# The gated recurrence moved from the mixers' stage into the tail of the index stage

## The chip, the cores and the metric

The kernel runs on one core of one Trainium2 chip. Its time is the device time of one launch in microseconds (us), here the median of several runs. Inside the core, TensorE (PE, with its weight loads as PEld) multiplies, VectorE (DVE), ScalarE (ACT) and GpSimd (POOL) do elementwise work, and SyncE (SP) and ACT issue DMAs. Every engine takes its own instructions in the order in which they were written, and waits on semaphores for the others. TensorE's granted clock has two levels in these profiles, 1.2 and 2.4 GHz; the profile prints the granted share (0.50 and 1.00).

## The reference

One inference step of one hybrid layer over T = 1072 tokens (16 meta tokens, 1024 prompt frames, 32 frames of a running stream): a SwiGLU step, then sparse attention and a gated linear recurrence side by side, then another SwiGLU step. What matters here, cut down:

```python
def mixer_inputs(h, w_in, lb):
    aq, ak, av, iq, ik, iw, bq, bf, bi, bg, ga, gb = split(h @ w_in)     # 5448 columns
    logf = log(lbh + (1 - lbh) * sigmoid(bf)); kk = (1 - lbh) * sigmoid(-bf)
    rq = silu(bq); rv = bi                                               # 4 heads of 128

def hgrn2_block(S, q, k, v, logf):            # the recurrence, block after block
    b = cumsum(logf)
    A = q k^T weighted by exp(b_t - b_s), causal
    o = A v + (q * exp(b)) S
    S_new = S * exp(b_end) + (k * exp(b_end - b))^T v

def dsa_block(...):   # index scores, top 256 keys of each query, then softmax attention over them

def mixer_output(h, oa, orec, gates, ...):
    on = orec * rsqrt(mean(orec^2) + eps) * gn;  ob = on * silu(bg)
    mixed = (sigmoid(ga) * (oa @ wa) + sigmoid(gb) * (ob @ wb)) @ wo
```

## The kernel before

The program is a chain of stages with a barrier between two of them: a first SwiGLU stage (to 836 us), the index stage, the mixers' stage, and a back stage that multiplies by `wa`, `wb`, `wo` and runs the second SwiGLU.

**Index stage** (`index_and_project`, to the barrier at 1452 us). `Projection` computes `h @ w_in` in 43 tiles of 128 columns. A tile is three chunks of tokens (384, 384, 304), and a chunk is 24 matmuls (8 contraction tiles, three products of the hi/lo split) into one of four PSUM banks. For each tile SP loads the weights, ACT rounds them (`split_hi`), POOL takes the rest (`split_lo`), PE multiplies, and ACT drains each chunk (`drain`, with the activation in it). Tiles 0 to 4 give the index queries and keys; PE then computes the index scores, with nine chunks put between them; DVE sums the scores, then searches the threshold of the 256 best keys for every query in a loop of 31 rounds and writes the masks. The other tiles run through meanwhile, and go on after DVE's search has ended. What the next stage has no room for (`bi`, `bg`, `ga`, `gb`, 24 tiles) is drained to a buffer and sent to HBM (`c.spill`); the attention queries `aq` stay on chip.

**Mixers' stage** (`mixers`, 1452 to 1862 us). Attention is 80 units, one for each block of queries and each of 8 heads, in ten blocks: seven prompt blocks of 128 queries with 272, 400, 528, 656, 784, 912 and 1040 keys, then the sample block (32 queries, 288 keys), then the first prompt block (144 keys) and the meta block (16). Each unit has four parts: scores on PE ("S", L807 and L808), the peaks on DVE (L1784) and the exponential on ACT (L1644); the turn of the probabilities on PE ("T", L1521) and its copy on ACT (L1659, L1663); the product with the values on PE ("V", L1537). PE's order is S of unit n+2, T of n, V of n-1 (`LOOK = 2`); on ACT the exponential of n+2 stands ahead of the copy of n. "Q" makes the stack of queries of a block, "X" turns its output.

The recurrence runs in 14 blocks (13 of 80 tokens, one of 32) and has parts of its own: "g", the sums of logarithms of a head on DVE; "e", 32 quarters, each an exponential on ACT (L1688) and a product on DVE (L1826); then for every block "k" and "v" (turn keys and values on PE, L1569, copied by ACT, L1700), "a" (L1585, then masked on DVE), "o" (L1597 and L1598, then kept by DVE, L1857) and "u" (the state's update, L1578, added on DVE, L1847 and L1852). Last, "n" normalises a head: POOL squares (L1472), PE sums over the partitions with a matrix of ones (L1610), ACT takes the root (L1706), DVE the reciprocal and the product (L1863, L1865), POOL multiplies the gate (L1482). `pass_order` lays the recurrence's parts between those of attention, 1.22 times as dense, so that one order serves PE, ACT and DVE.

Of the kernel before, what the change touches and what calls it, by code (L numbers as in the profile page):

```python
# [22 lines left out]
P = 128  # L23
# [873 lines left out]
SPILLED = [(col, j, func) for col, m, func in ((C_BI, 4, ACT.Copy), (C_BG, 4, ACT.Silu), (C_GA, 8, ACT.Sigmoid),  # L897
                                               (C_GB, 8, ACT.Sigmoid)) for j in range(m)]
SP_BI, SP_BG, SP_GA, SP_GB = 0, 4, 8, 16


def index_and_project(c, block, dram, st, f, norm):
# [9 lines left out]
    tiles = [[(C_IQ + P * j, P, 0)] for j in range(4)] + [[(C_IK, P, 0)]]  # L912
    NI = len(tiles)
    tiles += [[(C_BF + P * j, P, 0)] for j in range(4)]
    tiles += [[(C_AQ + DH * j, DH, 0), (C_AQ + DH * (j + 4), DH, DH)] for j in range(4)]
    tiles += [[(C_AK, P, 0)], [(C_AV, P, 0)]]
    tiles += [[(C_BQ + P * j, P, 0)] for j in range(4)]
    NK = len(tiles)
    tiles += [[(col + P * j, P, 0)] for col, j, _ in SPILLED]
    NTL = len(tiles)  # L920
# [24 lines left out]
    k_hi, k_lo = c.k_hi, c.k_lo  # L945
    queries = QueryStack(c, "ix", c.q_stack, [(2 * j, 2 * j + 1) for j in range(4)])
# [6 lines left out]
    spilled = [sem(f"spilled{i}") for i in range(3)]  # L953
# [8 lines left out]
    index = {x[:3]: n for n, x in enumerate(units)}  # L962
    blocks = [(n, b, QB) for n, b in enumerate(range(1, NB))] + [(NB - 1, "s", DEC)]
# [6 lines left out]
    def _(sp):  # L970
# [17 lines left out]
        n_out = store_rows(sp, ki_tok, dram["new_kidx_p"], dram["new_kidx_s"], ki_out)  # L988
        for n in range(NI + 3, NTL):
            pr.load(sp, n)  # L990
        sp.wait_ge(ki_out, n_out)

    @block.gpsimd
    def _(pool):
        pr.split_lo(pool, 0)
        pr.split_lo(pool, 1)
        pr.split_lo(pool, 2)
        pr.split_lo(pool, 3)
        pool.iota(dist[:].bitcast(I32), [[-1, LP]], base=LP - P, channel_multiplier=1).then_inc(dist_set, 1)
        for n in range(4, NTL):  # L1000
            pr.split_lo(pool, n)

    @block.tensor
    def _(pe):
# [45 lines left out]
        for n in range(NI + EARLY // 3, NTL):  # L1050
            for i in range(3):
                pr.multiply(pe, n, i)

    @block.scalar
    def _(act):
# [31 lines left out]
        def drain(n, i):  # L1087
            m = n - NI
            if m < 4:
                pr.drain(act, n, i, c.y[:, m, :])  # L1090
            elif m < 8:
                pr.drain(act, n, i, c.aq[:, m - 4, :], scale=qscale[:, m - 4:m - 3])
            elif m < 10:
                pr.drain(act, n, i, c.ak if m == 8 else c.av)
            elif n < NK:
                pr.drain(act, n, i, c.rq[:, m - 10, :], ACT.Silu)
            else:
                m = n - NK
                pr.drain(act, n, i, c.y[:, 5 + m % 3, :], SPILLED[m][2])
# [24 lines left out]
        for i in range(3):
            act.wait_ge(spilled[i], 16 * len(range(i, len(SPILLED), 3)))

    @block.vector
    def _(dve):
# [59 lines left out]

        dve.wait_ge(dist_set, 1)
# [67 lines left out]
        for n, b, rows in blocks:  # L1257
# [16 lines left out]
            settled()  # L1274


LOOK = 2
PACE = 1.22


def pass_order(att_blocks, n_rec):
# [9 lines left out]
    att = [("Q", 0)] + [("S", n) for n in range(LOOK)]  # L1291
    for n in range(units + 1):
# [978 lines left out]
```

## Time and profile before

| | us |
|---|---|
| median of 3 runs (2942.11 to 2946.82) | 2945.52 |
| the profiled execution | 2947.6 |
| its span, first to last instruction | 2945.9 |
| index stage's last projection chunk drained | 1447.4 |
| barrier to the mixers' stage | 1452.0 |
| first instruction of the back stage | 1862.5 |

Over the span PE is busy 93%, DVE 46%, ACT 23%, POOL 16%, and the mean granted clock is 0.949. The stages differ: in the tail of the index stage PE is never idle and DVE does nothing, while in the mixers' stage PE, DVE and ACT share the work and TensorE's clock is often at its lower level. So the figures are to be read stage by stage, in the windows and timelines below.

### The profile page before, as it was taken

How to read it: one execution, taken by the hardware profiler on the slowest of the kernel's cores; microseconds unless marked ns; L12 is line 12 of the kernel's file. 1: busy time of each engine (PE TensorE's matmuls, PEld its weight loads, DVE VectorE, ACT ScalarE, POOL GpSimd, SP SyncE). 2: the span in 40 equal slices, each digit the busy share in tenths (PEclk: the TensorE clock that was granted, in tenths of full speed). 3: DMA queues.
4: the chain of work that ended last, by engine and by line, in shares of the span. 5: the costliest groups of instructions: out<-in, count | busy, mean ns of one | idle time of the engine just before them, and what ended most of it. 6: DMA issues, size and time to landing. Idle time of an engine off the chain costs nothing. (4 is left out here: it accounts for less than half of the span.)

```text
span 2945.9 us, 41396 instructions
## 1 busy us (share of the span) xinstructions
PE 2730.8 (93%) x16384; PEld 2628.7 (89%) x16384; DVE 1341.0 (46%) x2842; ACT 668.3 (23%) x1135; POOL 485.8 (16%) x175
## 2 busy tenths in 40 slices
PE   8999999999977999999779986799999999999996
PEld 7999999999967799999768974699799999999995
DVE  2333333333254689992165437455543333333335
ACT  3111111111143522221255533200421111111102
POOL 1122111111010011222100002111111111222212
PEclk9999999999988999999859987799999999999998
DMA  4111111111021011232200000522011111111101
GB/s 146 44 43 43 48 55 54 43 43 30 1 71 44 15 44 44 96 95 89 97 1 31 1 1 8 183 75 80 29 44 43 43 43 43 43 43 44 55 16 60
DMA packets 143708, 149.13 MB, mean 51 GB/s; under 512 B 19648, under 2 KB 130336, under 8 KB 143472
## 3 DMA queue, kind: packets, MB, share of 16 engines
q1 hardware_dynamic: 140144, 134.45, 14.8%
q10 hardware_dynamic: 3456, 13.17, 1.1%
q8 instruction: 76, 1.25, 0.2%
q14 instruction: 32, 0.26, 0.0%
HBM read 123.82 MB, written 23.79 MB: 50 GB/s over the span
## 5 line engine op out<-in xcount | busy, mean ns | idle before, releaser
L475 DVE TENSOR_TENSOR ffn_prod<-ffn_gate,ffn_psu 128x384 f32<-128x384 f32 x132 | 69.5, 527 | 799.9 <-ACT ffn_gate L385 793.6
L67 PE MATMUL ffn_psd<-ffn_hid_hi,ffn_dn_hi 128*128 128x384 f32 (+1 forms) x1056 | 353.9, 335 | 12.7 <-DVE y L500 10.9
L67 PE MATMUL ixp_ps<-h_hi,ixp_hi 128*128 128x384 f32 (+1 forms) x1032 | 339.9, 329 | 20.2 <-ACT y L877 11.5
L67 PE MATMUL ffn_psg<-h_hi,ffn_up_hi 128*128 128x384 f32 (+1 forms) x1056 | 346.4, 328 | 8.4 <-DVE ffn_up_lo L400 6.6
L500 DVE TENSOR_TENSOR y<-y,ffn_psd 128x384 f32<-128x384 f32 (+1 forms) x480 | 250.9, 526 | 217.2 <-PE ffn_psd L69 217.2
L385 ACT ACTIVATE ffn_gate<-ffn_psg 128x384 f32<-128x384 f32 x132 | 61.9, 469 | 1259.3 <-PE ffn_psu L69 1259.2
L67 PE MATMUL ffn_psu<-h_hi,ffn_up_hi 128*128 128x384 f32 (+1 forms) x1056 | 344.0, 326 | 0.0
L68 PE MATMUL ffn_psg<-h_lo,ffn_up_hi 128*128 128x384 f32 (+1 forms) x1056 | 343.9, 326 | 0.0
L69 PE MATMUL ffn_psd<-ffn_hid_hi,ffn_dn_lo 128*128 128x384 f32 (+1 forms) x1056 | 343.8, 326 | 0.0
L68 PE MATMUL ffn_psd<-ffn_hid_lo,ffn_dn_hi 128*128 128x384 f32 (+1 forms) x1056 | 343.7, 325 | 0.0
L69 PE MATMUL ffn_psg<-h_hi,ffn_up_lo 128*128 128x384 f32 (+1 forms) x1056 | 343.1, 325 | 0.0
L69 PE MATMUL ffn_psu<-h_hi,ffn_up_lo 128*128 128x384 f32 (+1 forms) x1056 | 343.0, 325 | 0.0
L68 PE MATMUL ffn_psu<-h_lo,ffn_up_hi 128*128 128x384 f32 (+1 forms) x1056 | 342.1, 324 | 0.0
L68 PE MATMUL ixp_ps<-h_lo,ixp_hi 128*128 128x384 f32 (+1 forms) x1032 | 337.9, 327 | 0.0
L69 PE MATMUL ixp_ps<-h_hi,ixp_lo 128*128 128x384 f32 (+1 forms) x1032 | 336.7, 326 | 0.0
L404 POOL TENSOR_TENSOR ffn_dn_lo<-ffn_dn_raw,ffn_dn_hi 128x2048 fp32r<-128x2048 f32 x22 | 101.8, 4627 | 912.5 <-ACT ffn_dn_hi L378 912.5
L400 POOL TENSOR_TENSOR ffn_up_lo<-ffn_up_raw,ffn_up_hi 128x2048 fp32r<-128x2048 f32 x42 | 194.7, 4637 | 331.6 <-ACT ffn_up_hi L372 331.6
L67 PEld LDWEIGHTS ffn_psd<-ffn_hid_hi,ffn_dn_hi 128*128 128x128 f32 x1056 | 198.3, 188 | 28.4 <-DVE y L500 17.7
L67 PEld LDWEIGHTS ixp_ps<-h_hi,ixp_hi 128*128 128x128 f32 x1032 | 195.9, 190 | 21.4 <-issue 12.0
L67 PEld LDWEIGHTS ffn_psg<-h_hi,ffn_up_hi 128*128 128x128 f32 x1056 | 199.2, 189 | 9.2 <-DVE ffn_up_lo L400 6.8
L858 POOL TENSOR_TENSOR ixp_lo<-ixp_raw,ixp_hi 128x1024 fp32r<-128x1024 f32 x43 | 105.7, 2460 | 575.4 <-ACT ixp_hi L853 575.4
L68 PEld LDWEIGHTS ffn_psg<-h_lo,ffn_up_hi 128*128 128x128 f32 x1056 | 199.5, 189 | 0.3
(299 smaller groups left out, 4995.5 us busy)
## 6 DMA issues: line engine op xcount, KB each, us to landing
ffn_dn_raw<-in_ffn_wd SPq DMA_DIRECT2D x22, 1024.0 KB, 4.9
ffn_up_raw<-in_ffn_wg SPq DMA_DIRECT2D x20, 1024.0 KB, 5.4
ffn_up_raw<-in_ffn_wu SPq DMA_DIRECT2D x20, 1024.0 KB, 7.8
ixp_raw<-in_w_in SPq DMA_DIRECT2D x39, 512.0 KB, 3.8
spill<-y ACTq DMA_DIRECT2D x24, 536.0 KB, 2.7
mo_sig<-spill SPq DMA_DIRECT2D x32, 192.0 KB, 3.8
y<-spill SPq DMA_DIRECT2D x2, 2144.0 KB, 8.3
y<-y_spill SPq DMA_DIRECT2D x1, 4288.0 KB, 15.0
```

The source lines that it names most:

```text
L67: pe.matmul(out, w_hi, x_hi, start=first, stop=False)
L68: pe.matmul(out, w_hi, x_lo, start=False, stop=False)
L69: return pe.matmul(out, w_lo, x_hi, start=False, stop=last)
L385: act.activation(self.gate[:, k % 2, 0:w], self.ps_gate[k % banks][:, 0:w], ACT.Silu).then_inc(self.silu_done, 1)
L400: eng.tensor_tensor(self.up_lo[:, j], self.up_view(j), self.up_hi[:, j].bitcast(F32), ALU.subtract).then_inc(self.up_lo_done, 1)
L404: pool.tensor_tensor(self.dn_lo[:], self.dn_raw[:], self.dn_hi[:].bitcast(F32), ALU.subtract).then_inc(self.dn_lo_done, 1)
L475: dve.tensor_tensor(self.prod[:, k % 2, 0:w], self.gate[:, k % 2, 0:w], self.ps_up[k % banks][:, 0:w], ALU.mult).then_inc(self.prod_done, 1)
L500: dve.tensor_tensor(y, y, self.ps_dn[o % 2][:, 0:w], ALU.add).then_inc(self.y_done, 1)
L858: pool.tensor_tensor(self.lo[b], self.raw[:, n % 2], self.hi[b].bitcast(F32), ALU.subtract).then_inc(self.lo_done, 1)
```

## The change

The whole recurrence ("g", "e", "G", "k", "v", "u", "a", "o") becomes a class `Recurrence` that the index stage calls. `PROJECTED` gives the projection's tiles a new order: the recurrence's inputs `f` and `rq` first, then `ak`, `av`, `aq`, `ga`, three of `gb`, `bi`, the rest of `gb`, `bg`. `aq` is now spilled, `bi` is not (24 spilled tiles in both). After tile 10 ACT computes the recurrence's sigmoids and logarithms (`decay`); when DVE's search is over, DVE makes the four heads' sums; and from tile 35 on (`FIRST_STEP`) the last 24 chunks stand between the recurrence's parts, by `step_order`:

```diff
+def step_order(r):
+    chunks = [("P", n) for n in range(3 * STEP_TILES)]
+    out = []
+    for q in range(2 * r.NQ):
+        if q % 8 == 0:
+            out.append(chunks.pop(0))
+        out.append(("e", q))
+    out += [("G", 0), ("k", 0), chunks.pop(0), ("v", 0), chunks.pop(0), ("u", 0)]
+    for m in range(r.NRT):
+        more = m + 1 < r.NRT
+        out += [("k", m + 1)] * more + [("a", m)]
+        if chunks:
+            out.append(chunks.pop(0))
+        out += [("v", m + 1)] * more + [("o", m)]
+        if len(chunks) > r.NRT - m - 1:
+            out.append(chunks.pop(0))
+        out += [("u", m + 1)] * more
+    return out + chunks
...
-        for n in range(NI + EARLY // 3, NTL):
+        for n in range(NI + EARLY // 3, FIRST_STEP):
             for i in range(3):
                 pr.multiply(pe, n, i)
+        for what, n in order:
+            if what == "P":
+                pr.multiply(pe, FIRST_STEP + n // 3, n % 3)
...
+            if n == NI + 5:
+                rc.decay(act, s_mm, len(units))
+        for what, n in order:
+            if what == "P":
+                drain(FIRST_STEP + n // 3, n % 3)
+            elif what == "e":
+                rc.grow_quarter(act, n)
...
+        dve.memset(bit_f[:], 0.0).then_inc(searched, 1)
+        for h in range(BH):
+            rc.sums(dve, h)
```

In the mixers' stage the attention parts are left alone with "n", one after units 9, 19, 29 and 39, and the queries and the gate come back from HBM at its start:

```diff
-    rec = [("g", h) for h in range(BH)] + [("e", q) for q in range(2 * 4 * BH)] + [("G", 0)]
...
+        if n % 10 == 9 and norm:
+            att.append(norm.pop(0))
...
-                sp.dma_start(vals, c.spill[SP_BI:SP_BI + 4].rearrange("n p t -> p n t")).then_inc(vals_in, 16)
+                for part, spans in enumerate((((Q1, Q1 + QB),), ((Q1 + QB, LP),), ((LP, T), (0, Q1)))):
```

What stands in a row. On ACT, the first heads' decay factors: before, the first quarters of "e" stand between exponentials of attention in the mixers' stage (`mx_grow` is an "e", `mx_prob` an exponential, `mx_prob_t` a copy).

```order
L1644 ACTIVATE mx_prob,mx_total<-mx_prob,mx_bias 128x272
L1688 ACTIVATE mx_grow<-y 128x268
L1659 ACTIVATE mx_prob_t<-mx_t 128x256
L1663 ACTIVATE mx_prob_t<-mx_t 16x128
L1688 ACTIVATE mx_grow<-y 128x268
```

Now the same engine in the tail of the index stage, tiles 35 and 36 (`rc_grow` is an "e", `ix_stage` a drain with a sigmoid):

```order
L877 ACTIVATE ix_stage<-ixp_ps 128x384
L1081 ACT_TABLE_LOAD
L1081 ACTIVATE rc_grow<-y 128x268 x8
L877 ACT_TABLE_LOAD
L877 ACTIVATE ix_stage<-ixp_ps 128x384
L1081 ACT_TABLE_LOAD
L1081 ACTIVATE rc_grow<-y 128x268 x8
L877 ACT_TABLE_LOAD
L877 ACTIVATE ix_stage<-ixp_ps 128x304
```

The "e" of a group of eight stand together, with a drain and a table load on either side of each group.

On PE, a block of the recurrence: before, its matmuls (`mx_rkv`, `mx_rao`) lie between attention's (`mx_t`, `mx_o`, `mx_s`), here in the block of 656 keys.

```order
L1521 MATMUL mx_t<-ident,mx_prob 16x128
L1585 MATMUL mx_rao<-rq,mx_kk 80x80 x4
L1537 MATMUL mx_o<-mx_v_tok,mx_prob_t 128x64 x5
L807 MATMUL mx_s<-mx_k_hi,mx_stack 128x328
L808 MATMUL mx_s<-mx_k_lo,mx_stack 128x328
L807 MATMUL mx_s<-mx_k_hi,mx_stack 128x328
L808 MATMUL mx_s<-mx_k_lo,mx_stack 128x328
L1569 MATMUL mx_rkv<-ident,y 80x128 x4
```

Now, in the third block of the recurrence, "u", "k" and "a" stand in a row between two chunks of the projection (24 matmuls each, `ixp_ps`):

```order
L68 MATMUL ixp_ps<-h_lo,ixp_hi 128x384
L69 MATMUL ixp_ps<-h_hi,ixp_lo 128x384
L1030 MATMUL ix_ps<-rc_rv_tok,rc_rk_tok 128x128 x4
L1012 MATMUL ix_ps<-ident,rc_kk 80x128 x4
L1038 MATMUL ix_ps<-rq,rc_kk 80x80 x4
L67 MATMUL ixp_ps<-h_hi,ixp_hi 128x384
```

The matmuls that attention stood between are now between the projection's.

On DVE, the normalisation of a head: before, it stands behind the recurrence, in the block of 144 keys (unit 65's peaks, then "n" of head 0).

```order
L1784 ISA mx_prob,mx_peak<-mx_s,dist_2423 128x144
L1784 ISA mx_peak 128x1
L1790 TENSOR_SCALAR mx_peak_s,mx_bias<-mx_peak 128x1
L1863 RECIPROCAL y<-y 128x384
L1865 SCALAR_TENSOR_TENSOR rq<-rq,mx_gn,y 128x384
```

Now "n" of head 0 stands after unit 9, ahead of the peaks of unit 12 in the block of 400 keys:

```order
L2019 RECIPROCAL y<-y 128x384
L2021 SCALAR_TENSOR_TENSOR rq<-rq,mx_gn,y 128x384
L2019 RECIPROCAL y<-y 128x304
L2021 SCALAR_TENSOR_TENSOR rq<-rq,mx_gn,y 128x304
L1978 ISA mx_prob,mx_peak<-mx_s,score 128x400
L1978 ISA mx_peak 128x1
L1984 TENSOR_SCALAR mx_peak_s,mx_bias<-mx_peak 128x1
```

The six instructions of a head's "n" moved from the end of the stage to its first half, ahead of a unit's peaks.

## Rows read from the trace of the kernel before

**Rows 1.** Windows (window: us, busy and count of PE, PEld, DVE, ACT, POOL; clock; DMA share; GB/s).

```profile
1347.60:1447.40 99.80, 99.77 (x616) 99.52 (x615) 0.00 (x1) 18.38 (x32) 16.84 (x7) 1.00 0.23 76
...
1688.90:1756.80 67.90, 55.02 (x373) 49.26 (x371) 22.14 (x81) 22.66 (x48) 0.00 (x0) 0.87 0.00 1
...
1787.30:1839.40 52.10, 24.71 (x86) 16.49 (x85) 38.92 (x50) 17.34 (x37) 19.87 (x24) 0.64 0.02 6
```

**Rows 2.** Timeline (start, duration, engine, line, operation; idle before), DVE: the search's last instruction.

```profile
1347.15 0.45 DVE L1272 SCALAR_TENSOR_TENSOR score<-ix_scratch,ix_dist 32x288 f32<-32x288 f32 x1
```

**Rows 3.** Timeline of ACT, index stage: last drains of two tiles, one split.

```profile
1342.05 0.43 ACT L877 ACTIVATE y<-ixp_ps 128x304 f32<-128x304 f32 x1 [2.83 <-PE ixp_ps L69]
...
1353.76 0.42 ACT L877 ACTIVATE y<-ixp_ps 128x304 f32<-128x304 f32 x1 [2.83 <-PE ixp_ps L69]
1354.08 1.05 ACT L853 ACTIVATE ixp_hi<-ixp_raw 128x1024 fp32r<-128x1024 f32 x1
```

**Rows 4.** Timeline of ACT and DVE, opening of the mixers' stage.

```profile
1474.20 4.80 ACT L1635 ACTIVATE y<-y,mx_lb,mx_rest 128x1072 f32<-128x1072 f32 x4
...
1474.27 0.78 DVE L1750 TENSOR_SCALAR mx_kk<-mx_kk,mx_rest 128x1072 f32<-128x1072 f32 x1
...
1475.52 2.39 DVE L1752 TENSOR_TENSOR_SCAN y<-mx_keep,y 128x1072 f32<-128x1072 bf16 x1 [0.47 <-ACT y L1635]
...
1478.62 1.24 DVE L1761 TENSOR_TENSOR y<-y,mx_bmid 128x1040 f32<-128x1040 f32 x1
1479.02 1.28 ACT L1644 ACT_TABLE_LOAD   x1
```

**Rows 5.** Timeline, mixers' stage: one "e" on ACT and DVE.

```profile
1529.37 0.41 ACT L1688 ACTIVATE mx_grow<-y 128x268 f32<-128x268 f32 x1
...
1529.81 0.44 DVE L1826 TENSOR_TENSOR rq<-rq,mx_grow 128x268 f32<-128x268 f32 x1 [0.40 <-ACT mx_grow L1688]
```

**Rows 6.** Timeline of PE at full clock, blocks of 656 and 784 keys.

```profile
1600.54 1.16 PE L1578 MATMUL mx_ru<-mx_rv_tok,mx_rk_tok 80*128 80x128 f32 x8
1601.45 0.40 PE L807 MATMUL mx_s<-mx_k_hi,mx_stack 128*128 128x328 f32 x1
...
1602.79 0.60 PE L1569 MATMUL mx_rkv<-ident,mx_kk 128*80 128x128 f32 x4
1603.22 1.59 PE L1537 MATMUL mx_o<-mx_v_tok,mx_prob_t 128*128 128x64 f32 x12
1604.74 0.45 PE L807 MATMUL mx_s<-mx_k_hi,mx_stack 128*128 128x392 f32 x1
...
1605.56 0.73 PE L1585 MATMUL mx_rao<-rq,mx_kk 128*80 128x80 f32 x8
1606.12 0.82 PE L1521 MATMUL mx_t<-ident,mx_prob 128*128 128x128 f32 x6
...
1610.14 0.35 PE L1597 MATMUL mx_rao<-rq,mx_state 128*128 128x80 f32 x2
...
1611.89 0.37 PE L1537 MATMUL mx_o<-mx_v_tok,mx_prob_t 128*128 128x64 f32 x2
```

**Rows 7.** Timeline of PE at half clock, two scores in a row, block of 272 keys.

```profile
1506.41 0.59 PE L807 MATMUL mx_s<-mx_k_hi,mx_stack 128*128 128x272 f32 x1
...
1509.17 0.70 PE L807 MATMUL mx_s<-mx_k_hi,mx_stack 128*128 128x400 f32 x1
```

**Rows 8.** Timeline, block of 1040 keys: an exponential, and the turn that waits.

```profile
1703.65 1.16 ACT L1644 ACTIVATE mx_prob<-mx_prob,mx_bias 128x1040 f32<-128x1040 f32 x1 [3.65 <-DVE mx_peak_s L1790]
...
1705.44 0.28 PE L1521 MATMUL mx_t<-ident,mx_prob 128*16 128x128 f32 x1 [1.14 <-ACT mx_prob_t L1659]
1705.56 2.03 PE L1537 MATMUL mx_o<-mx_v_tok,mx_prob_t 128*128 128x64 f32 x16
```

**Rows 9.** Timeline of DVE: head 0's "n" begins, the next peaks begin.

```profile
1796.45 2.55 DVE L1863 RECIPROCAL y<-y 128x384 f32<-128x384 f32 x1 [2.72 <-ACT y L1706]
...
1805.23 0.30 DVE L1784 CUSTOM_DVE_ANT_0 mx_prob<-mx_s,dist 128x144 f32<-128x144 f32 x1
```

More of the change, by code:

```diff
@@ L911, in index_and_project @@
     ki_tok = c.y[:, 5, 0:len(TT) * DH].rearrange("p (t d) -> p t d", d=DH)
[L912 to L920, printed above, removed]
+    tiles = [[(C_AQ + DH * j, DH, 0), (C_AQ + DH * (j + 4), DH, DH)] if kind == "aq" else [(COLUMN[kind] + P * j, P, 0)]
+             for kind, j in PROJECTED]
+    NI, NTL = 5, len(tiles)
+    FIRST_BI = PROJECTED.index(("bi", 0))
     c.q_stack = c.at(c.AQ, "q_stack", [P, HEADS, QCOLS], F32R)
@@ L1000, in _ @@
         for n in range(4, NTL):
+            if n == NI + 6:
+                pool.wait_ge(s_mm, len(units))
+                rc.constants(pool)
             pr.split_lo(pool, n)
@@ L1087, in drain @@
         def drain(n, i):
[L1088 to L1096, printed above, removed]
-            else:
-                m = n - NK
-                pr.drain(act, n, i, c.y[:, 5 + m % 3, :], SPILLED[m][2])
+            kind, j = PROJECTED[n]
+            if kind == "f":
+                pr.drain(act, n, i, c.y[:, j, :])
+            elif kind in ("ak", "av"):
+                pr.drain(act, n, i, c.ak if kind == "ak" else c.av)
+            elif kind == "rq":
+                pr.drain(act, n, i, c.rq[:, j, :], ACT.Silu)
+            elif kind == "bi":
+                if i == 0:
+                    x = (j - 1) % 3
+                    if j >= 1:
+                        act.wait_ge(spilled[x], 16 * len(range(x, FIRST_SPILL[1] - FIRST_SPILL[0], 3)))
+                pr.drain(act, n, i, c.y[:, 4 + j, :])
+            else:
+                late = n >= FIRST_SPILL[2]
+                m = n - FIRST_SPILL[2 if late else 0]
+                out = stage[:, m % 2, :] if late else c.y[:, 5 + m % 3, :]
+                sent = late_spilled[m % 2] if late else spilled[m % 3]
+                if i == 0:
+                    if late and m == 0:
+                        act.wait_ge(searched, 1)
+                    if not late and m == 0:
+                        act.wait_ge(ki_out, 48)
+                        act.wait_ge(qs_set, 8)
+                    if m >= (2 if late else 3):
+                        act.wait_ge(sent, 16 * (m // (2 if late else 3)))
+                if kind == "aq":
+                    pr.drain(act, n, i, out, scale=qscale[:, j:j + 1])
+                else:
+                    pr.drain(act, n, i, out, ACT.Silu if kind == "bg" else ACT.Sigmoid)
+                if i == 2:
+                    pr.wait_drained(act, n)
+                    act.dma_start(c.spill[SP[kind] + j], out).then_inc(sent, 16)
             if i == 2 and n + 2 < NTL:
@@ L1342, in mixers @@
     units = [(b, h) for b in range(len(blocks)) for h in range(HEADS)]
-    NRT = NRB + 1
-    order = pass_order(len(blocks), NRT)
+    order = pass_order(len(blocks))
     piece_at, turn_at = {}, {}
@@ L1615, in make_stack @@
                     q0, m = blocks[b][0:2]
+                    for part in range(3 if b >= NB - 1 else 2 if b else 1):
+                        act.wait_ge(aq_in[part], 32 if part == 2 else 16)
                     if b >= 2:
```

499 lines of the change are left out of this document (277 added, 222 removed).

## The prediction

> **What bounds the kernel now.** I read the windows first, since the mean over the span hides that the two stages concerned have different limits. In the tail of the index stage PE is busy 99.77 of 99.80 us at full clock and DVE does nothing [rows 1]: the end of that stage is set by PE's work alone, and whatever PE is given there comes on top. In the mixers' stage no engine is full. The eight units of 1040 keys take 67.9 us with PE busy 55.0 and DVE 22.1 [rows 1], and the timeline shows why: an exponential of 1.16 us ends before its unit's copy can start, and PE's last turn waited 1.14 us for that copy [rows 8]. That is a chain through three engines, which two of the recurrence's instructions may lengthen or fill. Last, the 52.1 us from 1787.3 on hold hardly more than the four normalisations: DVE busy 38.9, PE at 0.64 of its clock [rows 1]. So the change takes PE work from a stage that waits and gives it to one that doesn't, and the question is what each side is worth.
>
> **Index stage, what is added.** DVE's search ends at 1347.6 [rows 2]. Then come the sums of four heads: a head is 0.78 for the keys' product, 2.39 for the scan, 1.24 for the last subtraction and some 0.7 for five small ones between (the scan starts at 1475.52, the subtraction ends at 1479.86, 4.3 in all) [rows 4], so 5.1 a head and 20.4 for four, and 0.9 for the block factors: 1368.9. Only then does DVE scale, since all "g" stand ahead of all "e".
>
> A tile takes 1353.76 - 1342.05 = 11.71 us [rows 3], and eight of them before 1447.4 begin at 1353.7. PE does four chunks (one tile and a chunk of 4.2, 15.9 us) and reaches "k" of block 0 at 1369.6. "k" waits for all 32 quarters. A quarter is 0.41 on ACT and 0.44 on DVE, which starts at once when ACT ends [rows 5]; with two buffers the pair turns over every 0.46: 14.7. Between the groups of eight, ACT loads the sigmoid's table, drains, and loads the exponential's, three times. A switch shows as 1.29 from the end of the logarithms (1474.20 + 4.80) to the end of the load [rows 4]; with a drain of 0.45 that is 3.0 each, and one split of 1.05 [rows 3]: 10.1. So "k" starts at 1368.9 + 14.7 + 10.1 = 1393.7, and PE stands idle for 24. `decay` on ACT after tile 10 (three passes of four, the logarithms' 4.8 [rows 4] and the sigmoids alike, with loads some 16) holds the drains for about as long as PE's four free banks last, 15.9; the 4 us that may be left over shorten this idle time and cost nothing. If the search ended earlier they would count.
>
> From 1393.7 PE still has 20 chunks, 93.7 - 15.9 = 77.8 us. The recurrence costs it, start to start at full clock: "u" 0.91 (1600.54 to 1601.45), "k" 0.43 (1602.79 to 1603.22), "v" as "k", "a" 0.56 (1605.56 to 1606.12), "o" 1.75 (1610.14 to 1611.89) [rows 6]: 4.1 a block, 53 for thirteen and 3 for the last. A first matmul behind another kind takes 0.1 more (two a block): 58 together. Waits: behind the last chunk of a tile ACT drains (0.42), issues the spill, splits (1.05 [rows 3]) and only then copies the values, 0.6 (0.42 for 304 columns [rows 3], scaled to 512); that ends about 2.8 after the chunk, while PE has "v" and "o", 2.2, to do before "u" needs it. In the blocks with one chunk this happens at three tiles: 2. After the idle time I take 3 for the clock, since at half clock a chunk costs twice as much. Bounds of these two: nothing and 20 (1.5 in each of 14 blocks). End: 1393.7 + 77.8 + 58 + 2 + 3 = 1534.5, against 1447.4: **+87**. Below 24 + 53 = 77 it can't come unless the quarters run faster than the rows show. SP, POOL: the bounds' two loads pass early, the sample state's load stands ahead of tile 40's, the constants (about 2 us of POOL) ahead of a `split_lo` with two tiles of lead; the states' stores are issued before the last chunk is drained. All these at nothing.
>
> What a table switch costs is seen once in a row: the load begins 0.02 us after the logarithms' end and is all there is [rows 4]. The Trainium skill ("ScalarE: Activation LUTs", section "What ACT_TABLE_LOAD costs") speaks against this step: it gives 2.66 us for every switch, a drain of 1.38 beside the load. This trace has the load but not that gap; by the page the six switches would cost 8 us more.
>
> **Mixers' stage, what is left.** Per-unit prices at full clock: scores 0.82 for 784 keys (1604.74 to 1605.56), a turn 0.11 a tile of keys, values 1.52 for twelve instructions (1603.22 to 1604.74), two a tile [rows 6]. PE alone then needs 2.4 us a unit for 528 keys, 2.9 for 656, 3.4 for 784, 3.9 for 912, 4.3 for 1040. Where the chain is longer than that, it sets the pace: for 528 keys 2.6; for 1040 keys the scores take 1.1 and DVE some 1.2 to the last peak (my estimate: three pieces on two banks), and from the exponential's start at 1703.65 to the end of the values (1705.56 + 2.03) it is 3.9 [rows 8]: 6.2. For the small blocks I take 2.0 (sample) and 1.6 (144 keys). At half clock a unit of 272 keys took 2.76 (1506.41 to 1509.17) [rows 7]; 400 keys scale to 3.6. I keep the half clock for these two blocks and three units of the next, as the opening of the stage is as thin as before. Sum: 22 + 29 + 25 + 23 + 27 + 31 + 50 + 16 + 13 = 236. Stacks and outputs, 1.6 in each of nine blocks: 15.
>
> The four "n" move, they don't go. DVE is held for 8.8 us by each, from the first reciprocal at 1796.45 to the next peaks at 1805.23 [rows 9], with 1.4 ahead of it for PE's ones and the root. PE can meanwhile do the parts that stand ahead of the first missing copy, about 1.4 units. That leaves 8 in the block of 400 keys, 9.4 in each of the others, and 1.5 each for a clock that falls in the pause: 41. Before, they took 52.1 with only five small units beside them [rows 1]. The bounds are 20 (the gap filled later by PE's slack) and 52.
>
> The opening: attention's first exponential was held by the logarithms until the load at 1479.02 had run [rows 4]; without them it follows the first peaks, 4.7 earlier, 23.6 after the barrier. The keys' and queries' preparation stays; the queries' first 128 columns are loaded beside the cache, whose load was waited for already: nothing. The meta block and the last output stay at 15.5. Stage: 23.6 + 236 + 15 + 41 + 15.5 = 331, against 1862.5 - 1452.0 = 410.5: **-79**. Bounds: 305 and 360.
>
> **Sum.** +87 - 79 = +8, the back stage unchanged. The profiled execution took 2947.6 (span 2945.9), so 2956 for one like it; the median lies 2.1 lower, and I give 2955, since small waits that a sum of rows leaves out mostly add.
>
> **The rivals.** *Forecast, 45%:* as above, 2955, its own range 2944 to 2968. *The recurrence doesn't fit between chunks, 20%:* ACT's order decides. If a value copy waits behind a drain and a table load or split in most blocks, not in three, each block loses up to 1.5 us on an engine that has nothing else to do. It decides as soon as ACT's queue behind a chunk is longer than PE's 2.2 us of "v" and "o". 14 x 1.5 = 21 more: 2976. For it speaks that ACT's split and copy alone are 1.6 [rows 3] of those 2.2; against it, that two thirds of the chunks have no split. *The attention left alone runs at PE's pace, 25%, the other side:* with DVE free of sums and scalings the clock rises in the first block, not in the third: 0.7 a unit in the first block, 1.5 in the second and in three units of the third, 22 together, or, as likely, the four "n" are hidden to their lower bound, 21: 2934. It decides whether windows of the first block reach 1.00. Against it: PE stayed at the lower level at 2.76 us a unit while nothing else held it [rows 7]. *Each table switch holds ACT for a load's length once more, 5%:* six switches stand between the groups of quarters, 6 x 1.28 [rows 4] = 8 more, 2963; the row on the logarithms speaks against it. This is the rule of the Trainium skill weighed above. *The change doesn't do what it says, 5%:* the projection's chunks don't cover the chain, because "k" of block 0 comes too late and the quarters are dearer (0.9 a pair instead of 0.46, as where ACT and DVE alternate strictly [rows 5]): 14 more, 2969.
>
> **How the numbers follow.** The likeliest case gives 2955. The range 2930 to 2980 takes in the other sign and the slower rival. A measurement of this kernel can tell about 0.2%, 6 us: faster means below 2940, slower above 2951. The forecast's range puts two thirds of its 45% above 2951, the rest within; the other side puts 20 of its 25 below 2940, and the slower rivals lie above. Faster 0.20, same 0.20, slower 0.60.
>
> **What would show it.** In the changed profile: PE idle some 24 us between the fourth chunk after tile 34 and the first turn of keys near 1394, ended by the last product of DVE or an ACT quarter; the last chunk drained near 1534, with about 0.5 us or less of waits in a block; the mixers' stage 331 us long, with four gaps of about 9 us in the exponentials at units 10 to 12, 20 to 22, 30 to 32 and 40 to 42; half clock until the block of 528 keys. I am wrong on the index side if the stage grows by under 77 or over 105, and on the mixers' side if it is shorter than 305 or longer than 360.

## The result, and the profile after

| | before | after |
|---|---|---|
| median (lowest to highest) | 2944.20 (2942.11 to 2946.82) | 3000.16 (2994.73 to 3001.58) |
| span of the profiled execution | 2945.9 | 2993.0 |
| last projection chunk drained | 1447.4 | 1539.0 |
| start of the mixers' stage | 1452.0 | 1543.4 |
| mixers' stage | 410.6 | 365.4 |

The ratio after to before is 1.0186, with a 95% interval from 1.0169 to 1.0204. The change costs 56 us. I had said 2955 and no more than 2980. By stages: the index stage ends 91.4 us later (I had +87), the mixers' stage is 45.2 us shorter (I had -79), the rest differs by under 1 us. So one side of the sum held and the other was 34 us short; it lies outside the bounds of 305 and 360 that I had given that stage. The stages make 47 us, as the spans do, and the medians 56: the profiled execution of the changed kernel was the fastest of its four (spans 2993.0 to 2999.9, mean clock 0.934 to 0.930), and the profiled execution of the kernel before (2947.6) stood 3.4 us above that kernel's median. Those 9 us are in no stage of the two profiles.

**Index stage.** The windows of the profile after: first the stretch in which PE waits, then the one from the first turn of keys to the last drain.

```profile
1369.90:1400.90 31.00, 3.79 (x23) 3.47 (x21) 17.58 (x44) 21.81 (x41) 2.34 (x1) 0.62 0.14 43
1400.90:1539.00 138.10, 137.45 (x1029) 136.00 (x1029) 42.06 (x71) 32.39 (x55) 12.20 (x5) 0.99 0.12 40
```

In the second stretch PE is busy 137.45 of 138.10 us at full clock, as it was in the tail before [rows 1]. The waits of PE from 1385 to 1545 (total, times, longest) have two rows:

```profile
PE ix_ps L1012 <- DVE rc_kk L1142: 27.2, 1, 27.2
PE ix_ps L1030 <- ACT rc_rv_tok L1100: 0.7, 2, 0.3
```

The first is "k" of block 0, held by the last quarter; the second is all that 14 blocks lost to copies.

**Mixers' stage.** The windows of the blocks of 400, 528, 656, 784, 912 and 1040 keys and of the sample block, each from its first exponential to the next block's:

```profile
1586.00:1625.40 39.40, 30.41 (x117) 25.48 (x117) 21.46 (x54) 15.73 (x40) 5.34 (x6) 0.54 0.00 1
1625.40:1667.10 41.70, 34.02 (x156) 30.72 (x156) 19.48 (x60) 17.45 (x40) 5.08 (x6) 0.58 0.00 1
1667.10:1710.60 43.50, 33.58 (x195) 30.62 (x194) 20.63 (x62) 19.35 (x46) 5.08 (x6) 0.77 0.00 1
1710.60:1745.80 35.20, 33.44 (x191) 30.83 (x190) 13.15 (x54) 17.15 (x44) 0.00 (x0) 0.74 0.00 1
1745.80:1787.20 41.40, 33.10 (x226) 29.36 (x226) 22.76 (x62) 22.86 (x48) 2.81 (x3) 0.92 0.00 1
1787.20:1849.50 62.30, 53.51 (x255) 46.66 (x254) 14.04 (x67) 20.39 (x44) 0.00 (x0) 0.64 0.00 1
1849.50:1877.10 27.60, 25.09 (x143) 19.99 (x142) 7.71 (x38) 10.24 (x37) 0.00 (x0) 0.62 0.00 0
```

Read the columns clock and PE together. PE is busy 33.44 of 35.20 us in the block of 784 keys, although the recurrence's matmuls are gone, because it runs at 0.74 of its clock. The block of 1040 keys has PE busy 53.51 us; before, with the recurrence's matmuls in it (373 instead of 255), it was 55.02 us, at 0.87 [rows 1]. Over the whole stage PE's busy time fell from 325.6 to 298.4 us, 27 us for work that I had priced at 58 at full clock. Most of the missing gain went there, into slower matmuls; the rest lies with the pauses of "n", below.

### The profile page after: what moved, and what is told of

Its sections match the earlier page's. It is cut to its first block and busy times, and to the rows that moved or that the text cites. A ratio compares the mean times of both kernels' runs of the same rounds, so it can differ in the third digit from the quotient of the medians.

```text
span 2993.0 us, 41411 instructions
## 1 busy us (share of the span) xinstructions
PE 2768.1 (92%) x16384; PEld 2662.5 (89%) x16384; DVE 1354.6 (45%) x2842; ACT 690.8 (23%) x1149; POOL 488.5 (16%) x175
## 5 line engine op out<-in xcount | busy, mean ns | idle before, releaser
L385 ACT ACTIVATE ffn_gate<-ffn_psg 128x384 f32<-128x384 f32 x132 | 61.8, 468 | 1258.9 <-PE ffn_psu L69 1258.8
L68 PE MATMUL ixp_ps<-h_lo,ixp_hi 128*128 128x384 f32 (+1 forms) x1032 | 339.4, 329 | 0.0
L67 PEld LDWEIGHTS ffn_psd<-ffn_hid_hi,ffn_dn_hi 128*128 128x128 f32 x1056 | 198.3, 188 | 28.3 <-DVE y L500 18.6
L67 PEld LDWEIGHTS ixp_ps<-h_hi,ixp_hi 128*128 128x128 f32 x1032 | 197.6, 191 | 25.3 <-issue 15.6
```

The costliest lines, as they stand in the source:

```text
L67: pe.matmul(out, w_hi, x_hi, start=first, stop=False)
L68: pe.matmul(out, w_hi, x_lo, start=False, stop=False)
L385: act.activation(self.gate[:, k % 2, 0:w], self.ps_gate[k % banks][:, 0:w], ACT.Silu).then_inc(self.silu_done, 1)
```

## The experiments

All times of a block are from its first exponential to the next block's. The table is worked out from the exponentials' starts in each trace; "no n" is the kernel without the normalisation, "cut" is `split_rec`, and the second column is my sum without "n", with 1.6 in each block for stacks and outputs. Each column is one trace, and the same block with the same instructions can differ between two kernels by some us: 656 keys took 25.8 and 30.1 in "no n" and "n last", and in `e_heads` below it is more.

| block | predicted | after | no n | n last | fill 1040 | cut | before |
|---|---|---|---|---|---|---|---|
| opening | 23.6 | 24.5 | 23.1 | 25.2 | 24.5 | 23.1 | 28.3 |
| 272 | 23.6 | 18.2 | 18.1 | 18.1 | 18.2 | 25.7 | 30.9 |
| 400 | 30.6 | 39.4 | 29.0 | 29.0 | 39.4 | 43.3 | 30.4 |
| 528 | 26.6 | 41.7 | 30.5 | 27.9 | 41.7 | 25.3 | 32.0 |
| 656 | 24.6 | 43.5 | 25.8 | 30.1 | 43.4 | 33.5 | 33.2 |
| 784 | 28.6 | 35.2 | 28.8 | 28.8 | 35.1 | 35.1 | 43.1 |
| 912 | 32.6 | 41.4 | 32.2 | 32.2 | 41.4 | 36.6 | 38.9 |
| 1040 | 51.6 | 62.2 | 61.3 | 61.8 | 51.2 | 65.1 | 68.0 |
| sample | 17.6 | 27.6 | 31.6 | 31.6 | 23.5 | 28.0 | 30.5 |
| 144 | 14.6 | 16.3 | 16.3 | 46.4 | 15.8 | 50.9 | 59.7 |
| rest | 15.5 | 15.4 | 15.4 | 24.0 | 15.4 | 24.2 | 15.6 |
| stage | 290 and 41 for "n" | 365.4 | 312.1 | 355.1 | 349.7 | 390.8 | 410.6 |

Two theories stood against each other after the first reading. A: without the recurrence's matmuls TensorE is too thinly occupied, and its clock stays low. B: the pauses of the four "n" drop the clock, and the units behind them pay.

**"n" at the end** (`n_last`).

```diff
-        if n % 10 == 9 and norm:
+        if n >= 65 and n % 2 and norm:
             att.append(norm.pop(0))
```

> The changed kernel with the four "n" moved from behind units 9, 19, 29 and 39 to behind units 65, 67, 69 and 71 of attention, in the block of 144 keys, about where the kernel before has them; all else as in the changed kernel. Theory A (TensorE is too thinly occupied once the recurrence's matmuls are gone, with or without the pauses): the four gaps of 13 to 17 us vanish from the first half and some 50 us come back at the end, while most of the stage up to the block of 1040 keys still runs at 1.2 GHz; the mixers' stage stays between 355 and 375 us (365.4 in the changed kernel). Theory B (each pause of an "n" lets the clock fall, and the units behind it pay): without the pauses the blocks of 528 to 912 keys run at 2.4 GHz, at the unit prices of the prediction, so the 44 us of excess over them up to unit 56 go, and the stage is 330 to 345 us.

Measured: ratio 1.0130 (1.0100 to 1.0159), the stage 355.1 us. The total is where A put it, the blocks are not. Those of 784 and 912 keys went to full clock (1.00) and to 28.8 and 32.2 us, my prices within 0.4 us; that is B. The blocks of 1040 keys and of the sample stayed as slow as they were; that is A. Their windows:

```profile
1734.90:1796.70 61.80, 52.45 (x256) 45.77 (x254) 14.07 (x67) 20.38 (x43) 0.00 (x0) 0.65 0.00 1
1796.80:1828.50 31.70, 30.11 (x144) 24.32 (x142) 7.83 (x40) 10.29 (x38) 0.00 (x0) 0.50 0.00 1
```

There is no "n" before or in them, and the clock is 0.65 and 0.50. In these two traces, moving "n" was worth 10.3 us.

**"n" left out** (`no_n`).

```diff
-        if n % 10 == 9 and norm:
-            att.append(norm.pop(0))
...
-                square(0)
-                for h in range(BH):
-                    ...
```

> The changed kernel with the four normalisations "n" left out of PE, ACT, DVE and POOL (the recurrence's output is not normalised and not gated); its price is read from the mixers' stage. My prediction had 41 us net for the four. If that term was right, the stage goes from 365.4 to 324 us. Theory A (thin TensorE work alone keeps the clock low): the blocks of 656, 784 and 1040 keys stay at 4 to 5 us and 9 to 10 us a unit, and the stage is 315 to 330. Theory B (the pauses drop the clock): these blocks fall to 2.9, 3.4 and 6.2 us a unit, and the stage is near 290.

Measured: ratio 0.9983 (0.9968 to 0.9998), the stage 312.1 us, between the two. The windows of the blocks of 784, 912 and 1040 keys and of the sample:

```profile
1668.90:1697.70 28.80, 26.58 (x200) 24.57 (x198) 12.98 (x56) 17.14 (x43) 0.00 (x0) 1.00 0.01 1
1697.70:1729.90 32.20, 29.97 (x222) 27.20 (x220) 14.18 (x56) 18.85 (x43) 0.00 (x0) 1.00 0.00 1
1729.90:1791.20 61.30, 52.62 (x254) 45.68 (x253) 14.11 (x66) 20.28 (x43) 0.00 (x0) 0.65 0.00 1
1791.20:1822.80 31.60, 30.01 (x143) 24.25 (x142) 7.79 (x40) 10.26 (x37) 0.00 (x0) 0.50 0.00 1
```

Each theory has its blocks: the pauses explain most of the excess at 400 to 912 keys, and not the 1040 keys and the sample. Nor do they explain all of the rest: with no pause at all the clock is 0.50 for 272 and 400 keys and 0.62 for 528, and in `n_last` still 0.83 for 656. The four "n" are worth 365.4 - 312.1 = 53.3 us in the middle of the stage, and 355.1 - 312.1 = 43.0 at its end. One can see the clock fall in this kernel's timeline, at the second unit of 1040 keys (start, duration, engine, line, operation, idle before):

```profile
1734.41 2.03 PE L1828 MATMUL mx_o<-mx_v_tok,mx_prob_t 128*128 128x64 f32 x16
1734.50 1.16 ACT L1880 ACTIVATE mx_prob<-mx_prob,mx_bias 128x1040 f32<-128x1040 f32 x1 [2.34 <-DVE mx_peak_s L1974]
...
1739.10 1.16 ACT L1880 ACTIVATE mx_prob<-mx_prob,mx_bias 128x1040 f32<-128x1040 f32 x1 [2.34 <-DVE mx_peak_s L1974]
...
1740.89 0.28 PE L1812 MATMUL mx_t<-ident,mx_prob 128*16 128x128 f32 x1 [1.71 <-ACT mx_prob_t L1895]
...
1741.01 3.19 PE L1828 MATMUL mx_o<-mx_v_tok,mx_prob_t 128*128 128x64 f32 x16
...
1747.56 1.16 ACT L1880 ACTIVATE mx_prob<-mx_prob,mx_bias 128x1040 f32<-128x1040 f32 x1 [6.09 <-DVE mx_peak_s L1974]
```

The sixteen products with the values (of units of 912 keys, since PE is two to three units behind these exponentials) take 2.03 us in one unit and 3.19 in the next, and the distance of two exponentials goes from 4.60 to 8.46. Part of that step is the longer chain and not the clock: with filler and the clock at 1.00 it goes from 5.25 to 6.77 at the same place (`fill_1040`). Ahead of the fall stands nothing but the units' own chain: the last turn waits 1.71 us for a copy that stands behind the exponential on ACT.

**Useless work for PE.** These two kernels add matmuls and take nothing away.

```diff
+                def fill(n):
+                    for _ in range(6 if 46 <= n < 60 else 0):
+                        pe.transpose(ps_n[0][:, 384:512], c.ident[:], c.ident[:])
...
                     elif what == "T":
+                        fill(n)
                         turn(n)
```

> The same six transposes a unit, but only from unit 46 to 59: the last units of 912 keys, the block of 1040 keys and half of the sample block. Theory A: the units of 1040 keys fall from 9 to 10 us each to 6.5 to 8, and the stage is 10 to 25 us shorter than the 365.4 of the changed kernel, with the rest of the stage as it was. Rival C: they take 0.7 to 1.4 us more each, and the stage is 10 to 15 longer.

Measured: ratio 1.0133 (1.0102 to 1.0164), the stage 349.7 us, 15.7 shorter than in the changed kernel. The windows of the two blocks, and what PE waited for in the first of them:

```profile
1787.80:1839.00 51.20, 40.87 (x308) 36.24 (x306) 14.04 (x67) 19.96 (x44) 0.00 (x0) 1.00 0.00 1
1839.00:1862.50 23.50, 21.16 (x178) 17.60 (x175) 7.72 (x38) 9.94 (x38) 0.00 (x0) 1.00 0.00 1
```

```profile
PE mx_t L1822 <- ACT mx_prob_t L1910: 7.0, 6, 1.7
PE mx_s L807 <- DVE mx_peak L1983: 3.3, 7, 0.6
```

With 308 matmuls instead of 255 PE is busy 40.87 us instead of 53.51, the clock is 1.00, and the block takes 51.2 us, near my price for it (51.6), though the filler is in it: 0.65 us more between exponentials where both kernels ran at full clock (5.26 and 5.25 for 4.61 and 4.60), so up to 5 for the block. Rival C, that the long units are long for the chain alone, falls: the chain's waits are still there, the same 7 us, and the block is 11 us shorter.

`fill_all` has such a line with `6 if n < 72 else 0`, none for two units behind each "n".

> The changed kernel with six more transposes of 128 x 128 (the identity by itself, into a bank of PSUM that only "n" uses, never read) ahead of every unit's turn of the probabilities, units 0 to 71, except for two units behind each "n". They are useless work, about as much as the recurrence's matmuls gave PE per unit: 0.11 us each at full clock (the turns of the trace), 0.7 a unit, 44 for 64 units. Theory A: the granted clock rises to 2.4 GHz for most of the stage from the block of 400 or 528 keys on, as it did with the recurrence there, a unit of 656 keys takes 3.3 to 3.7 instead of 4 to 5, one of 1040 keys 6.5 to 8 instead of 9.5, and the stage gets SHORTER by 10 to 30 us in spite of the added work. Rival C (the long units are long for the three-engine chain or for something else than the clock): the stage grows by 20 to 60 us.

Measured: ratio 1.0108 (1.0078 to 1.0137), the stage 347.0. The direction is A's, but most of it lies in the last blocks again (51.9 and 24.6 us); the blocks up to 784 keys gained 9.3 us together, and the one of 912 keys lost 6.6. Here are the blocks of 272, 400, 656 and 912 keys:

```profile
1567.70:1584.10 16.40, 15.56 (x110) 14.39 (x110) 7.12 (x36) 9.68 (x33) 0.00 (x0) 0.90 0.01 1
1584.10:1620.60 36.50, 24.06 (x154) 21.33 (x153) 21.24 (x52) 15.58 (x40) 5.70 (x6) 0.77 0.00 1
...
1659.10:1701.30 42.20, 34.16 (x243) 31.75 (x242) 20.61 (x60) 19.57 (x47) 5.08 (x6) 0.90 0.00 1
...
1736.40:1784.40 48.00, 40.66 (x262) 36.61 (x261) 22.82 (x62) 22.92 (x48) 2.82 (x3) 0.86 0.00 1
```

The filler raised the clock from 0.50 to 0.90 for 272 keys, from 0.54 to 0.77 for 400 and from 0.77 to 0.90 for 656, and these blocks gained only 1.3 to 2.8 us: what the clock gave, the six transposes and the pauses of "n" took. A unit of 656 keys took 5.3 us where theory A had 3.3 to 3.7.

**The recurrence's opening in the index stage** (`e_heads`).

```diff
-    for q in range(2 * r.NQ):
-        if q % 8 == 0:
-            out.append(chunks.pop(0))
-        out.append(("e", q))
+    for h in range(BH):
+        for _ in range(2 if h else 1):
+            out.append(chunks.pop(0))
+        out += [("s", x) for x in ((0, 1), (2,), (3,), ())[h]]
+        out += [("e", q) for q in range(8 * h, 8 * h + 8)]
+    out.append(chunks.pop(0))
```

> The changed kernel with the "e" of the index stage in another order: the quarters of one head stand together (both halves, eight), DVE makes the sums of heads 2 and 3 behind the quarters of heads 0 and 1 and not ahead of all quarters, and eight of the 24 chunks instead of four stand ahead of "k" of block 0, two between the heads. The mixers' stage is untouched. If my reading of the opening of the recurrence is right (PE idle because "k" waits for all 32 quarters, those for sums and table loads), "k" of block 0 starts near 1388 instead of 1401 with four more chunks (15.9 us) behind it, PE's idle time there falls from 30 us to some 3, and the stage ends 20 to 28 us earlier; what of the 28 is missing is waiting in blocks that have only one chunk to cover them. Rival: with 16 chunks for 14 blocks the chain of copies between PE and ACT is no longer covered, every block loses 1.5 us or more, and the stage ends less than 12 us earlier.

Measured: ratio 1.0120 (1.0093 to 1.0147). "k" starts at 1395.0 (I had 1388), PE waits 7.1 us for it and not 27.2, and the mixers' stage starts at 1522.9, 20.5 us earlier; the copies of all blocks cost PE 1.2 us, so the rival falls. The windows ahead of "k" and from "k" to the last drain, and then the block of 912 keys of the same kernel, in the stage that was not touched:

```profile
1354.00:1395.00 41.00, 33.91 (x208) 33.58 (x206) 33.15 (x63) 28.46 (x51) 7.44 (x3) 0.97 0.27 86
1395.00:1518.50 123.50, 122.28 (x933) 120.56 (x933) 38.69 (x71) 32.42 (x54) 9.47 (x4) 0.98 0.11 36
```

```profile
1723.90:1772.80 48.90, 40.92 (x227) 36.45 (x226) 22.89 (x62) 22.88 (x48) 2.82 (x3) 0.76 0.00 1
```

That block has the same instructions as in the changed kernel and took 48.9 us at clock 0.76 instead of 41.4 at 0.92. The untouched stage is 9.9 us longer in this trace, so only part of the 20.5 arrives in the total (the span is 14.3 shorter). Where the clock drops is not settled by the order of the work alone, and a difference of some 10 us between two traces of this stage, like the 10.3 of `n_last`, is a size that this variation can make or hide. What stands above it, or was seen again, are the 53.3 us of "n" and the 11 us of the block of 1040 keys under filler (51.2 in two kernels, 51.9 in a third, against 61.3 to 62.2 in four without).

**The recurrence cut in two** (`split_rec`). The sigmoids, logarithms, "g", "e" and "G" stay in the tail of the index stage, the parts with matmuls go back between the units. In the diff, the first piece is of the index stage, the second of the mixers' order; `FIRST_PACE` is 3.3 and `PACE` 4.9 units a block.

```diff
+    for _ in range(4):
+        out.append(chunks.pop(0))
     for q in range(2 * r.NQ):
-        if q % 8 == 0:
-            out.append(chunks.pop(0))
         out.append(("e", q))
+        if q % 8 == 7:
+            out += [chunks.pop(0) for _ in range(3)]
-    out += [("G", 0), ("k", 0), chunks.pop(0), ("v", 0), chunks.pop(0), ("u", 0)]
...
+    for m in range(n_rec):
+        step = FIRST_PACE if m < 4 else PACE
+        parts = [("k", m + 1), ("a", m), ("v", m + 1), ("o", m), ("u", m + 1)] if m + 1 < n_rec else [("a", m), ("o", m)]
+        rec += [(t + step * (i + 0.5) / len(parts), x) for i, x in enumerate(parts)]
+        t += step
```

> The recurrence cut in two. What ACT and DVE do alone (the sigmoids and logarithms, the sums "g", the 32 quarters "e", the factors of the blocks) stays in the tail of the index stage, between the projection's last chunks, as in the changed kernel; but PE gets none of the recurrence there, and its blocks ("k", "v", "u", "a", "o") go back to the mixers' stage, spread between the units of attention 0 to 60, with "n" behind units 65, 67, 69 and 71. Theory A (the recurrence's matmuls are nearly free in the mixers' stage, because that stage waits and because they keep the clock at 2.4 GHz; what cost time there was DVE's and ACT's part in the opening): the index stage ends where it did before the change, up to 4 us later (near 1452 to 1456); the blocks of 656 to 912 keys run at full clock; the mixers' stage takes 380 to 395 us against 410.6 in the kernel before, and the kernel 2920 to 2935, faster than before the change. Rival D (moving anything to the index stage only shifts time): 2940 to 2955.

Measured: 2930.56 us, ratio 0.9938 (0.9919 to 0.9957): 0.6% faster than the kernel before. The stage boundaries, the stage's 390.8 us and the total are all where theory A had put them, and rival D falls. The windows: first the tail of the index stage and the block of 1040 keys, then the blocks of 528, 656 and 784:

```profile
1354.00:1450.50 96.50, 96.02 (x594) 95.77 (x592) 33.31 (x65) 45.54 (x76) 17.50 (x7) 1.00 0.22 74
...
1677.50:1742.60 65.10, 53.68 (x322) 47.85 (x321) 18.77 (x74) 21.60 (x46) 0.00 (x0) 0.81 0.02 5
```

```profile
1547.00:1572.30 25.30, 25.20 (x212) 23.90 (x211) 15.75 (x63) 14.76 (x39) 0.00 (x0) 1.00 0.01 2
1572.30:1605.80 33.50, 30.60 (x246) 28.79 (x246) 16.33 (x62) 17.34 (x45) 0.00 (x0) 1.00 0.00 1
1605.80:1640.90 35.10, 33.52 (x267) 31.20 (x267) 17.08 (x62) 18.48 (x47) 0.00 (x0) 1.00 0.00 1
```

In the tail PE is busy 96.02 of 96.50 us, and DVE's 33.31 and most of ACT's 45.54 us lie beside it: this half of the recurrence costs 2.9 us there (1454.9 against 1452.0). The 14 blocks cost the mixers' stage 390.8 - 355.1 = 35.7 us ("n" stands in the same place in both kernels; one trace each, with the variation above), against the 60 us that they cost in the index stage (138.1 less 77.8 for the chunks) beside 27.2 of waiting. The block of 400 keys, 43.3 us, is slower than before: the first blocks of the recurrence stand densely there, and I did not follow that up.

**Filler on top.** In all three, four transposes of the identity stand ahead of each turn of units 46 to 59, into the bank that the turn then overwrites; `split_fill_n` has 32 more ahead of the turns of units 68, 70, 72 and 74.

```diff
+                    count = 4 if 46 <= n < 60 else 0
+                    if count:
+                        fill(n, count)
                     pe.wait_ge(exp_done, n + 1)
```

> The cut recurrence (split_rec), with four useless transposes of the identity ahead of each turn of units 46 to 59 (into the bank that the turn then overwrites). Its block of 1040 keys ran at a mean granted clock of 0.81 and took 65.1 us. Theory A: the clock stays at 2.4 GHz there, the block takes 52 to 57 us and the sample block a little less, and the kernel is 8 to 12 us shorter than split_rec, 2918 to 2923. Rival C (with the recurrence's matmuls in the stage PE has enough work, and more only adds): 14 units of 0.5 to 0.9 more, 2936 to 2942.

> As split_fill, with 32 of these transposes more ahead of the turns of units 68, 70, 72 and 74, where PE waits for the exponential behind an "n". Theory A: they lie inside the pause that DVE makes (8.8 us each), keep the clock up, and the two or so units and the ones products between two "n" run twice as fast: another 3 to 8 us less than split_fill. If the pause is DVE's alone and nothing of PE is on its path, no change, within 2 us.

> The kernel before, unchanged but for the same four transposes ahead of each turn of units 46 to 59. Its block of 1040 keys ran at a mean clock of 0.87 and took 68.0 us with some five blocks of the recurrence beside it. Theory A: the clock goes to 1.00 and the block to 58 to 64 us; the kernel 4 to 10 us shorter. If the gain of split_rec was nothing but such a chance of the clock, this kernel reaches it too (2930).

Measured: `split_fill` 2927.53 us, ratio 0.9925 (0.9902 to 0.9949); `split_fill_n` 2927.90, 0.9937 (0.9916 to 0.9957); `before_fill` 2946.73, 0.9996 (0.9985 to 1.0006). The block of 1040 keys in `split_fill` and in `before_fill`:

```profile
1679.50:1740.80 61.30, 51.08 (x354) 46.02 (x353) 18.88 (x74) 21.63 (x47) 0.00 (x0) 0.91 0.02 5
```

```profile
1685.40:1748.60 63.20, 53.04 (x409) 47.92 (x408) 22.13 (x81) 22.81 (x48) 0.00 (x0) 0.97 0.00 1
```

Both are shorter than without (65.1 and 68.0), but by 4 to 5 us. For `before_fill` that lies in the 58 to 64 that I had given the block, for `split_fill` outside its 52 to 57. The totals can't be told from those of the kernels without filler: the intervals of `split_rec` and the two `split_fill` overlap, and that of `before_fill` holds 1. So all three forecasts of a shorter kernel failed. The 32 transposes in each pause of "n" changed nothing: the block of 144 keys took 48.9 us with them and 48.8 without, so that pause is DVE's. With the recurrence's matmuls in the stage little is left for filler to mend. And since filler alone brings the kernel before nothing, the gain of `split_rec` is not that of a better clock in the block of 1040 keys.

**All mendings of the changed kernel at once** (`all_mended`): `e_heads`, `n_last`, and six transposes for units 24 to 59.

> The changed kernel with all three mendings at once, and the recurrence's matmuls still in the index stage: the "e" by heads as in e_heads (20.5 us), the four "n" behind units 65 to 71 as in n_last (10.3), six useless transposes ahead of each turn, here of units 24 to 59 (15.7 for units 46 to 59 in fill_1040). If the parts add up, the index stage ends near 1523, the mixers' stage takes 335 to 345, and the kernel 2944 to 2954, the time of the kernel before at best: what remains against split_rec is the recurrence's 58 us of PE in a stage that has no slack for them. If it comes under 2935, the place of the recurrence's matmuls was not what counted.

Measured: 2957.73 us, ratio 1.0043 (1.0028 to 1.0057). The index stage ends at 1523.5, as expected; the mixers' stage takes 345.8, more than the 335 to 345 I had given it and 6.4 above 355.1 - 15.7 = 339.4, and the total is above my 2944 to 2954. The blocks of 1040 keys and the sample gained again (51.2 and 23.5 us), but those of 784 and 912 keys, already at clock 1.00 in `n_last`, took 32.7 and 36.1 instead of 28.8 and 32.2: there the six transposes are 7.8 us of plain extra work. It is still slower than the kernel before, and 27 us slower than the cut recurrence.

## Why the prediction was wrong

**Index stage, right.** DVE's search ended 4.5 us later than I took from rows 2, and one small copy was long:

```profile
1351.68 0.45 DVE L1609 SCALAR_TENSOR_TENSOR score<-ix_scratch,ix_dist 32x288 f32<-32x288 f32 x1
...
1360.33 2.19 DVE L1123 COPY rc_bmid<-y 128x13 f32<-128x13 f32 x1
...
1367.30 0.18 DVE L1123 COPY rc_bmid<-y 128x13 f32<-128x13 f32 x1
...
1374.54 0.78 DVE L1142 TENSOR_TENSOR rq<-rq,rc_grow 128x268 f32<-128x268 f32 x2
```

With 4.5 and 2.0 us the two make up most of the 7.2 us by which "k" came later (1400.9 for 1393.7). A head's sums took 4.9 to 5.0 where the copy was short (I had 5.1), and from the first product to "k" it was 26.3 (I had 24.8 for quarters and switches). The search's 4.5 us arose in its loop: it has the same instructions as before, but single short ones were slow, one `ix_trial` 2.19 us instead of 0.23; I did not find out why. PE waited 27.2 us (24), although "k" came 7.2 later, since PE itself was 4.1 late: 3.4 us it had waited for a drain behind `decay`, which cost nothing, as I had said. From "k" to the last drain it was 138.1 (I had 140.8): less 77.8 for the chunks, 60.3 are left for the recurrence with its waits and the clock (63), and the copies took 0.7 of it instead of 2. The rival that the recurrence doesn't fit between chunks falls with that 0.7. With the 4.1 that makes 27.2 + 60.3 + 4.1 = 91.6 to the last drain and 91.4 to the barrier, for 87.

What the switches cost, ACT's rows between the groups of quarters show; these are one pair:

```profile
1377.05 0.78 ACT L1081 ACTIVATE rc_grow<-y 128x268 f32<-128x268 f32 x2 [0.21 <-DVE rq L1142]
1377.84 1.28 ACT L877 ACT_TABLE_LOAD   x1
1379.13 0.49 ACT L877 ACTIVATE ix_stage<-ixp_ps 128x384 f32<-128x384 f32 x1
1379.64 1.28 ACT L1081 ACT_TABLE_LOAD   x1
1380.93 0.74 ACT L1081 ACTIVATE rc_grow<-y 128x268 f32<-128x268 f32 x2
```

From the end of the exponential (1377.83) to the start of the drain it is 1.30 us, the load alone. The rival with a gap beside each load falls. The Trainium skill ("ScalarE: Activation LUTs", section "What ACT_TABLE_LOAD costs") gives 2.66 us for a switch; by these rows it is half of that where the two functions follow each other at once.

**Mixers' stage, wrong, at two terms.** The first is the unit prices of the last large blocks. I had priced all of them from rows at full clock, for 1040 keys from rows 8, and had written "I keep the half clock for these two blocks and three units of the next". For 400 to 912 keys this held when no pause disturbed it (the column "no n" is off by 3.9 us at most). For 1040 keys the price was about right too, 51.2 us at full clock, filler included, for my 51.6, but the clock it stands for wasn't there: 61.3 to 62.2. There is luck in that price: I had joined an exponential, a turn and products of rows 8 as one unit's chain, and they belong to three units (sixteen products are a unit of 912 keys; one of 1040 has eighteen). The sample block was 31.6 against 17.6, of which 8.1 are the clock (23.5 with filler) and at most 5.9 my price. Together these two blocks make 23.7 us in the kernel without "n", all others -1.1, in which errors cancel: 272 keys were 5.4 dearer in my sum than measured, 528 keys 3.9 cheaper.

The warning stood in rows 1: the block of 1040 keys ran at 0.87 even with the recurrence's matmuls in it, in the stage's only large block with much waiting of PE (busy 55.0 of 67.9 us). I read that number as a part of the block's time, and not as a clock that would fall further if PE lost work. My clock rival asked only whether the clock would rise earlier in the stage. That it would come down late in it was no case of mine.

The second is "n": 41 predicted, 53.3 measured. A head's "n" in the block of 528 keys (the last row of the peaks, then PE's ones, ACT's root, DVE's reciprocal and the next peaks):

```profile
1646.66 0.08 DVE L1984 DVE_READ_ACCUMULATOR mx_peak_s<-mx_peak 128x1 f32 x1
...
1650.22 2.55 DVE L2019 RECIPROCAL y<-y 128x384 f32<-128x384 f32 x1 [3.49 <-ACT y L1934]
...
1659.00 0.42 DVE L1978 CUSTOM_DVE_ANT_0 mx_prob<-mx_s,score 128x264 f32<-128x264 f32 x1
```

```profile
1648.23 2.07 PE L1867 MATMUL mx_n<-y,mx_ones 128*128 128x384 f32 x6
```

```profile
1648.25 1.28 ACT L1934 ACT_TABLE_LOAD   x1
1649.54 1.46 ACT L1934 ACTIVATE y<-mx_n,mx_eps 128x384 f32<-128x384 f32 x3
```

The hold of 8.8 us from rows 9 is right (1650.22 to 1659.00). Ahead of it I had put 1.4; it is 3.5 here, 3.8 and 4.1 for the next two heads, since DVE's way to the root passes through an exponential, its copies and a table load on ACT (head 0 has other work of DVE there). That is 7.1 us for the three. The row that I quoted said so: 2.72 us of idle time stand in its brackets [rows 9]. My terms also add up to 8 + 3 x 9.4 + 4 x 1.5 = 42.2, not to 41. What remains I put down to the clock that falls in the pause, without having it apart: the block of 784 keys has no "n" in it and still takes 35.2 us behind three of them, 28.8 without.

So 22.6 and 12.3 make the 34.4 us, within 0.5. Of the other steps, the opening (24.5 for 23.6), the last blocks (15.4 for 15.5) and the half clock in the first two blocks held (0.50 in "no n", though a unit of 272 keys took 2.3 us there and not 2.76); that the queries and the gate come from HBM cost nothing.

**The sign was right**, for the reason given: PE's work went from a stage that waits to one that doesn't. Its size was wrong since I let PE's lighter load cost nothing. By the runs, the recurrence's matmuls cost about 36 us in the mixers' stage and 60 in the index stage, and on top stood 27 us of PE's waiting and some 10 for "n" in the middle, this last within the variation between traces.

## What to carry to other kernels

Before matmuls are taken out of a stage that runs partly below full clock, price what is left at both clocks, block by block; a window below 1.00 at a chain-bound place is a warning that the clock may be held there by the very work that is to be moved. Split a job by engine before it is moved: what only DVE and ACT do went under a PE-bound stretch for 2.9 us, while its matmuls were cheaper where PE had gaps. And take the time ahead of a hold from the idle time in the row's own brackets, not from the sum of the instructions one remembers.

## What the hardware showed that was not expected

Six useless transposes in each of fourteen units made the mixers' stage 15.7 us shorter: 308 matmuls took PE 40.87 us, 255 took 53.51. The clock fell to 1.2 GHz in units whose longest wait of PE was 1.7 us, and stayed there although PE was busy 53.51 of 62.30. With filler the longest wait was 1.7 us too and the clock stayed at 1.00, so it isn't that wait alone; what the clock needs was not measured. The Trainium skill ("TensorE: Matmul & The Clock Gate", section "HAM oscillation — how this bites in real kernels") describes long waits between bursts as what drops the clock; this trace has the drop with short ones, and the trace with filler has waits as long without a drop.

DVE took 2.19 us for one copy of 13 columns, of head 1, where the same copy took 0.17 to 0.18 for the other heads; in `e_heads` it was head 1's again, 2.19 us. I did not test why.
